# Three of four sums of weight blocks by accumulating transfers, one by VectorE, in a two-branch decoder layer

## What was changed

The order of a pair's operands, the place of the sums and the banks of the partial results are changed. P's block (`chain`) and the block beside it (`other`) get buffers of their own, loaded ahead, and P runs in the middle of the pair before. VectorE makes one sum (`chain + other`, for U). GpSimd issues three transfers that add a weight block from memory onto such a buffer: W's onto `chain` after U's split, Z's onto `chain` after W's split, V's onto `other` after the first sum. The signs of two token sums change with it. P, W and V accumulate in one bank (`sum_b`), which ScalarE copies out after each of the three. The raw blocks have a ring of four instead of six; 19 blocks a pair are read instead of 16.

```diff
-LOADS = 16
-DEEP = 6
-OP_P, OP_U, OP_W, OP_Q, OP_Z, OP_V, OP_R = 0, 1, 2, 3, 4, 5, 8
-PLAIN = (6, 7, 9, 10, 11, 12, 13, 14, 15, 16, 17, 18)
-LAST_X, FIRST_Y, LAST_Y = 12, 13, 18
+LOADS = 14
+OP_Q, OP_U, OP_W, OP_V, OP_Z, OP_R, OP_P = 0, 1, 5, 7, 10, 11, 14
+PLAIN = (2, 3, 4, 6, 8, 9, 12, 13, 15, 16, 17, 18)
+RINGED = (0, 2, 3, 4, 6, 8, 9, 11, 12, 13, 15, 16, 17, 18)
+FIRST_X, LAST_X, FIRST_Y, LAST_Y = 2, 9, 12, 18
...
+            def load_chain(p):
+
+                if p >= 1:
+                    sp.wait_ge(low_split, number(p - 1, OP_Z) + 1)
+                load_block(chain, p, 0, 0).then_inc(chain_loaded, 16)
+
+            def load_other(p):
+
+                if p >= 1:
+                    sp.wait_ge(low_split, number(p - 1, OP_V) + 1)
+                load_block(other, p, 1, 0).then_inc(other_loaded, 16)
...
+            def add_block(dst, p, x, k0):
+
+                return pool.dma_start(dst.rearrange("p (k c) -> p k c", k=KS),
+                                      w_in_v[:, k0:k0 + KS, PAIR_COLS[p] + x * N:PAIR_COLS[p] + (x + 1) * N], accum_op=ALU.add)
+
+            def sum_w(p):
+
+                pool.wait_ge(low_split, number(p, OP_U) + 1)
+                add_block(chain, p, 1, KS).then_inc(chain_summed, 16)
+
+            def sum_z(p):
+
+                pool.wait_ge(low_split, number(p, OP_W) + 1)
+                add_block(chain, p, 0, KS).then_inc(chain_summed, 16)
+
+            def sum_v(p):
+
+                pool.wait_ge(other_loaded, 16 * p + 16)
+                pool.wait_ge(first_sum, p + 1)
+                add_block(other, p, 1, KS).then_inc(other_summed, 16)
...
+            sum_v(0)
+            sum_w(0)
             for c in range(KW):
+                if c % 2 == 0:
+                    sum_z(c // 2)
                 pool.wait_ge(iq_turned, c + 1)
                 spill(iq_b, iq_away, iq_spilled)
...
                 fetch(iq_x, iq_away, iq_landed)
+                if c % 2 == 0:
+                    sum_v(c // 2 + 1)
+                else:
+                    sum_w(c // 2 + 1)
+            sum_z(4)
...
                 if o == OP_P:
-                    dve.wait_ge(*loaded(first + 1))
+                    dve.wait_ge(other_loaded, 16 * p + 16)
                     dve.wait_ge(low_split, n + 1)
-                    dve.tensor_tensor(b11, b12, b11, ALU.subtract).then_inc(sums_ready, 1)
-                elif o == OP_U:
-                    dve.wait_ge(*loaded(first + 2))
-                    dve.wait_ge(low_split, n + 1)
-                    dve.tensor_tensor(b11, b22, b11, ALU.subtract).then_inc(sums_ready, 1)
-                elif o == OP_W:
-                    dve.wait_ge(*loaded(first + 3))
-                    dve.wait_ge(low_split, n + 1)
-                    dve.tensor_tensor(b11, b21, b11, ALU.subtract).then_inc(sums_ready, 1)
-                elif o == OP_Q:
-                    dve.wait_ge(sums_ready, 4 * p + 3)
-                    dve.tensor_tensor(b12, b22, b12, ALU.subtract).then_inc(sums_ready, 1)
+                    dve.tensor_tensor(chain, chain, other, ALU.add).then_inc(first_sum, 1)
...
+                    if o == OP_W:
+                        act.copy(pair_out(p, 1, 0), sum_b).then_inc(kept_b, 1)
+                    elif o == OP_V:
...
+                        act.copy(pair_out(p, 0, 1), sum_b).then_inc(kept_b, 1)
...
                 elif o == OP_W:
-                    if p >= 1:
-                        pe.wait_ge(part_ready, 3 * p)
-                    mm = terms(sum_b, slot, 0, *mixed_tokens(1), start=True, stop=True)
...
+                    pe.wait_ge(kept_b, 3 * p + 1)
+                    mm = terms(sum_b, slot, 0, *mixed_tokens(1))
+                elif o == OP_V:
+                    pe.wait_ge(kept_b, 3 * p + 2)
+                    mm = terms(sum_b, slot, 0, *mixed_tokens(2), stop=True)
```

More of the change, by code:

```diff
@@ L72 @@
 OPS = 19
-LOADS = 16
-DEEP = 6
-OP_P, OP_U, OP_W, OP_Q, OP_Z, OP_V, OP_R = 0, 1, 2, 3, 4, 5, 8
-PLAIN = (6, 7, 9, 10, 11, 12, 13, 14, 15, 16, 17, 18)
-LAST_X, FIRST_Y, LAST_Y = 12, 13, 18
-AFTER = (1, 3, 5, 6, 7, 8, 9, 10, 11, 12, 13, 14, 15, 16, 17, 18)
+LOADS = 14
[3 more added lines that the diff above has]
+FIRST_X, LAST_X, FIRST_Y, LAST_Y = 2, 9, 12, 18
+AFTER = (2, 3, 3, 4, 6, 8, 9, 9, 12, 13, 13, 15, 16, 17, 18, 18)
 FIRST = 5 * SUB
@@ L196, in scaled_of, with ring_loaded, raw_of @@
             return scaled[0][:, k:k + count] if k < 2 * KS else scaled[1][:, k - 2 * KS:k - 2 * KS + count]
[L198 to L211, removed]
-        def plain_loaded(slot, turn):
-            return raw_loaded[slot], 16 * (SUB + PAIRS * LOADS // DEEP + turn)
+        def ring_loaded(p, o):
+            m = LOADS * p + RINGED.index(o)
+            return raw_loaded[m % RING], 16 * (SUB + m // RING + 1)
+        def plain_loaded(slot, turn):
+            return raw_loaded[slot], 16 * (SUB + PAIRS * LOADS // RING + turn)
+        def raw_of(p, o):
+            if o in (OP_P, OP_U, OP_W, OP_Z):
+                return chain
+            return other if o == OP_V else raw[:, (LOADS * p + RINGED.index(o)) % RING]
         def pair_out(p, x, t):
@@ L254, in trunk @@
                   keep[:, 0, 12 * N:18 * N].rearrange("p (k s) -> p k s", s=SEQ)]
+        chain, other = (keep[:, t, 10 * N:12 * N] for t in range(T))
         mixed = keep[:, 0, 8 * N:10 * N].rearrange("p (i k s) -> p i k s", k=KS, s=P)
@@ L302, in trunk @@
         ident_ready, small_loaded = sem("ident_ready"), sem("small_loaded")
-        raw_loaded = [sem(f"raw_loaded{s}") for s in range(DEEP)]
+        raw_loaded = [sem(f"raw_loaded{s}") for s in range(RING)]
         high_split = sem("high_split")
@@ L315, in trunk @@
         mixed_ready, again_high, again_low = sem("mixed_ready"), sem("again_high"), sem("again_low")
-        sums_ready, kept_a, part_ready = sem("sums_ready"), sem("kept_a"), sem("part_ready")
+        chain_loaded, other_loaded, first_sum = sem("chain_loaded"), sem("other_loaded"), sem("first_sum")
+        chain_summed, other_summed = sem("chain_summed"), sem("other_summed")
+        kept_b, part_ready = sem("kept_b"), sem("part_ready")
         ws_loaded = sem("ws_loaded")
@@ L379, in _, with load_block @@
                     load(SUB * (2 + c) + g, g % RING, KS * g, w_in_v, I_Q + IQW * c, IQW)
+            def load_block(dst, p, x, k0):
+                return sp.dma_start(dst.rearrange("p (k c) -> p k c", k=KS),
+                                    w_in_v[:, k0:k0 + KS, PAIR_COLS[p] + x * N:PAIR_COLS[p] + (x + 1) * N])
+            def load_chain(p):
[6 more added lines that the diff above has]
+                load_block(other, p, 1, 0).then_inc(other_loaded, 16)
             sp.wait_ge(sq_done, 2 * T)
+            load_chain(0)
+            load_other(0)
             for p in range(PAIRS):
[L382 to L389, removed]
+                for i, o in enumerate(RINGED):
+                    if i == 9 and p + 1 < PAIRS:
+                        load_other(p + 1)
+                    if i == 11 and p + 1 < PAIRS:
+                        load_chain(p + 1)
+                    m = LOADS * p + i
+                    sp.wait_ge(low_split, FIRST - RING + m + 1 if m < RING else
+                               number((m - RING) // LOADS, RINGED[(m - RING) % LOADS]) + 1)
+                    x, k0 = load_place(o)
+                    load_block(raw[:, m % RING], p, x, k0).then_inc(raw_loaded[m % RING], 16)
             for c, col in enumerate(PLAIN_COLS):
                 for g in range(SUB):
-                    load(SUBN + SUB * c + g, (SUBN + g) % RING, KS * g, w_in_v, col)
+                    if c == 0 and g < RING:
+                        sp.wait_ge(low_split, SUBN - 3 + g)
+                    load(SUBN + SUB * c + g, g % RING, KS * g, w_in_v, col)
             with sp.Fori(0, 4) as j:
@@ L396, in _ @@
                         n = SUBP * b + g
-                        load(SUBP0 + 3 * SUBP * j + n, (SUBN + n) % RING, KS * g, p_v[b], N * j)
+                        load(SUBP0 + 3 * SUBP * j + n, n % RING, KS * g, p_v[b], N * j)
             sp.wait_ge(yl_ready, 12)
@@ L402, in _ @@
                 j, g = paired(n)
-                load(SUBO + n, (SUBN + n) % RING, KS * g, w_o_v, N * j)
+                load(SUBO + n, n % RING, KS * g, w_o_v, N * j)
             with sp.Fori(2, 4) as j:
                 for g in range(SUB):
-                    load(SUBO + SUB * j + g, (SUBN + g) % RING, KS * g, w_o_v, N * j)
+                    load(SUBO + SUB * j + g, g % RING, KS * g, w_o_v, N * j)
             sp.wait_ge(merge_ready, 4 * T)
@@ L489, in _ @@
                 causal(score[:, c:c + P], score_masked, QUARTERS * n)
+            sum_v(5)
+            sum_w(5)
+            sum_z(5)
+            sum_v(6)
+            sum_w(6)
+            sum_z(6)
             pool.wait_ge(mask_ready, 1)
@@ L496, in _ @@
             for h in range(HEADS):
+                if h == 5:
+                    sum_v(7)
```

(225 more changed lines are left out.)

## The computation

```python
h    = rmsnorm(x, norm_g)                       # (256, 2048)
proj = einsum('bsd,de->bse', h, w_in)           # w_in: 2048 x 18512
(a_u, a_v, a_z, b_bg, b_cg, b_x, b_z, c_q, c_k, c_v, c_z,
 i_q, i_k, i_w, g_a, g_b, g_c) = split_columns(proj)
y_a = spatial_gating(a_u, a_v, a_ws, a_b) * silu(a_z)
y_b = short_gated_conv(b_bg, b_cg, b_x, b_conv) * silu(b_z)
y_c = dsa_attention(c_q, c_k, c_v, i_q, i_k, i_w, rel_bias, 64) * silu(c_z)
m   = sigmoid(g_a)*(y_a @ p_a) + sigmoid(g_b)*(y_b @ p_b) + sigmoid(g_c)*(y_c @ p_c)
out = rmsnorm(x + m @ w_o, final_g)
```

## The kernel as it stood

| what | value |
|---|---|
| time, median of 3 runs | 1090.52 us (1087.63 to 1092.43) |
| profiled execution, its own time | 1090.73 us |
| its span in the profile | 1089.0 us |
| TensorE matmul busy | 1036.7 us (95%) |
| VectorE busy | 785.2 us (72%) |
| ScalarE busy | 526.4 us (48%) |
| GpSimd busy | 192.3 us (18%) |
| granted TensorE clock, mean | 0.986 |
| moved by the DMA queues | 227.56 MB, 209 GB/s |
| share of the DMA engines: SyncE's queue, GpSimd's queue | 57.7%, 7.4% |

### One profiled run, no edit

The page is one execution under the profiler, slowest core; times in us unless marked ns, Lnnn a source line. Parts: engine busy times, 40 slices in busy tenths (PEclk is TensorE's granted clock), DMA queues, the critical chain, the costliest instruction groups (busy, mean ns, idle before and its releaser), DMA issues.

```text
span 1089.0 us, 12591 instructions
## 1 busy us (share of the span) xinstructions
PE 1036.7 (95%) x4636; PEld 855.5 (79%) x4636; DVE 785.2 (72%) x979; ACT 526.4 (48%) x617; POOL 192.3 (18%) x276
## 2 busy tenths in 40 slices
PE   9998999999988989989899998989999999999997
PEld 7898878787767878778787877878887888888886
DVE  6468776868687786868789697877566566666455
ACT  6535544444454444546444453544345544544444
POOL 0101111111110026123232231123412001111003
PEclk9999999999999999999999999999999999999999
DMA  8767738374553837558494865748877567778663
GB/s 323 245 173 216 245 98 277 102 265 149 180 191 119 272 96 251 170 185 271 128 305 146 274 205 192 235 134 279 260 232 228 190 197 230 234 223 288 225 192 138
DMA packets 113785, 227.56 MB, mean 209 GB/s; under 512 B 9992, under 2 KB 16160, under 8 KB 113344
## 3 DMA queue, kind: packets, MB, share of 16 engines
q1 hardware_dynamic: 103680, 202.54, 57.7%
q0 software_dynamic: 9904, 23.75, 7.4%
q10 hardware_dynamic: 144, 0.52, 0.1%
HBM read 213.66 MB, written 13.12 MB: 208 GB/s over the span
## 4 chain that ended last, share of the span: by engine, by line
PE 75%; DVE 14%; ACT 5%; issue 2%; DMA 2%; POOL 1%; SPq 0%; DVEq 0%; ACTq 0%; POOLq 0%
PE psum L1515 14%; PE psum L1516 14%; PE psum L1517 14%; PE psum L1379 10%; PE psum L1381 10%; PE psum L1380 10%; DVE wl L878 5%; ACT wh L602 4%; DVE raw L887 1%; DVE raw L883 1%; DVE raw L891 1%; DMA early<-started 1%; DVE keep L1029 1%; DVE keep L887 1%; DVE keep L883 1%
## 5 line engine op out<-in xcount | busy, mean ns | idle before, releaser
L1515 PE MATMUL psum<-wh,hh 128*128 128x512 f32 x756 | 298.7, 395 | 4.7 <-DVE wl L878 4.7
L1516 PE MATMUL psum<-wl,hh 128*128 128x512 f32 x756 | 295.0, 390 | 0.0
L1517 PE MATMUL psum<-wh,hl 128*128 128x512 f32 x756 | 294.9, 390 | 0.0
L602 ACT CAST wh<-raw 128x1024 fp32r<-128x1024 f32 x175 | 183.1, 1052 | 221.7 <-PE psum L1517 131.9
L878 DVE TENSOR_TENSOR wl<-raw,wh 128x1024 fp32r<-128x1024 f32 x175 | 213.7, 1225 | 88.9 <-ACT wh L602 87.8
L866 DVE TENSOR_TENSOR wl<-raw,wh 128x1024 fp32r<-128x1024 f32 (+1 forms) x144 | 169.6, 1179 | 135.2 <-ACT wh L588 107.0
L588 ACT CAST wh<-raw 128x1024 fp32r<-128x1024 f32 x108 | 113.9, 1055 | 147.5 <-PE psum L1381 146.0
L1515 PEld LDWEIGHTS psum<-wh,hh 128*128 128x128 f32 x756 | 142.5, 188 | 37.3 <-DVE wl L878 5.4
L1517 PEld LDWEIGHTS psum<-wh,hl 128*128 128x128 f32 x756 | 142.3, 188 | 29.9
L1516 PEld LDWEIGHTS psum<-wl,hh 128*128 128x128 f32 x756 | 142.5, 188 | 29.4
L602 ACT CAST wh<-keep 128x1024 fp32r<-128x1024 f32 x91 | 95.1, 1051 | 116.7 <-PE psum L1517 70.4
(11 more groups left out here) (226 smaller groups left out, 1067.7 us busy)
## 6 DMA issues: line engine op xcount, KB each, us to landing
raw<-w_in SPq DMA_DIRECT2D x188, 512.0 KB, 5.1
keep<-w_in SPq DMA_DIRECT2D x76, 512.0 KB, 5.0
raw<-w_o SPq DMA_DIRECT2D x32, 512.0 KB, 4.3
raw<-w_in SPq DMA_DIRECT2D x24, 368.0 KB, 3.3
raw<-p_c SPq DMA_DIRECT2D x16, 512.0 KB, 3.8
raw<-p_a SPq DMA_DIRECT2D x16, 512.0 KB, 4.2
raw<-p_b SPq DMA_DIRECT2D x16, 512.0 KB, 5.0
early<-started SPq DMA_DIRECT2D x6, 768.0 KB, 11.2
```

The lines of the kernel that those rows point to most:

```text
L602: act.copy(wh[:, n % RING], src).then_inc(high_split, 1)
L1515: pe.matmul(dst, high[j], w_h[:, j], start=start and j == 0, stop=False, skip_group_check=True)
L1516: pe.matmul(dst, high[j], w_l[:, j], start=False, stop=False, skip_group_check=True)
L1517: mm = pe.matmul(dst, low[j], w_h[:, j], start=False, stop=stop and j == KS - 1, skip_group_check=True)
```

## On the chip

Change in run time: -4.2%.

The changed kernel takes 1044.65 us (median of 4 runs, 1044.18 to 1045.46) against 1091.17 us before in the same comparison: 46.5 us less, a ratio of 0.9579 (95% interval 0.9555 to 0.9603). The profiled execution took 1044.3 us, with a span of 1042.3 us against 1089.0 us.

What follows compares the result with a forecast made beforehand. The prediction took TensorE to bound the kernel, idling 35.9 us ahead of mixed-token products, mostly released by VectorE. It expected about 30 us back: 1090.5 - 30 = 1060 us, with 1050 to 1092 us in 8 of 10 cases.

Steps and rivals of the forecast that it cites:

- VectorE's chain of cast, split and sum, 3.5 us a link against 1.4 us of products, makes TensorE idle: Ahead of the products with mixed tokens: cast, split and sum take 3.5 us per special operand, its six matmuls 1.4 us.
- the sums taken off VectorE: In each pair: three of the four sums leave VectorE, 3.7 us a pair; credited within the about 30 us expected back.
- the plain operands put between: Between special operands: plain ones of twelve matmuls, 2.8 us each, hide a chain of 3.5 us.
- 35.9 us of idle time, about 30 of them back, 1060 us: Ahead of the products with mixed tokens, 14 pairs: 35.9 us idle, about 30 expected back, 1090.5 - 30 = 1060 us.
- W might still wait where GpSimd is held by a spill: W's operand in some pairs: the reason given for expecting about 30 of the 35.9 us back.
- The lower end of the range, 1050 us: Whole kernel: 1050 to 1092 us was expected in 8 of 10 cases.
- a danger for W's sum: GpSimd's queue: issue behind other work, with a transfer of some 17 us, brings W 5 us late in each pair.
- An accumulating transfer that lands within 8 to 12 us costs nothing: Weight sums by GpSimd's queue: a landing within 8 to 12 us is hidden by operands and four buffers of slack.
- a transfer of 17 us: Accumulating transfers: at some 17 us, 70 us lost against 36 won, about 1125 us; chance of slower 0.18.
- The slack was put at four operands, some 8 us: From the split of U to that of W: four operands, some 8 us, with four buffers of slack behind.

## Afterwards

### Why the prediction was right on the direction and too small on the gain

- **Main cause.** TensorE before waited, in 13 of 14 pairs, for an evacuation by VectorE that came late behind a chain of VectorE work: special operands stood next to each other, each needing a split and then a sum before the next could be cast. Leaving the sums out of the old order took the idle time ahead of the mixed products from 35.9 us to 0.3 us and the kernel to 1035.1 us. What cures it in the changed kernel is the new order, with the buffers and the bank that it needs: with plain operands between the special ones and all sums still on VectorE the kernel took 1043.9 us, as fast as the change itself (1044.65 us; ratios 0.9578 and 0.9579).
- **"VectorE's chain of cast, split and sum, 3.5 us a link against 1.4 us of products, makes TensorE idle": right.** After the change 0.5 us of the 35.9 us are left.
- **Two reasons taken as one.** The prediction credited both the sums taken off VectorE and the plain operands put between, in one term. The plain operands are enough, as the 1043.9 us show. The transfers are not enough: with the sums on them but W directly behind U the kernel took 1137.75 us in its one run, slower than before, since a transfer of some 6 us then stands in the chain in place of a sum of 1.2 us. A chain without any sum would also do in the old order (1035.1 us), but that leaves out part of the computation.
- **"35.9 us of idle time, about 30 of them back, 1060 us": the step that failed, a mis-sized term.** It counted only the idle time of one group and kept 6 us back, because W might still wait where GpSimd is held by a spill. Ahead of the mixed products, W's among them, TensorE then waited 0.5 us in all, so 35.4 us came back. Waits elsewhere fell by 5.0 us and a new one of 7.0 us came: all listed waits fell by 33.4 us, from 44.4 to 11.0. Put at nothing were the products at half rate behind the gaps (55 before, 9 after, 9.2 us) and what a gap costs beyond its idle time (some 0.24 us each, 3.8 us). Together these make 46.4 of the 46.7 us between the spans. The lower end of the range, 1050 us, lay above the measured time for that reason.
- **A new wait was not foreseen.** TensorE stood 7.0 us for the spatial gating's table, whose load stood behind an accumulating transfer in GpSimd's order. With that load issued first the kernel took 1034.5 us. GpSimd's order was named as a danger for W's sum, not for the other work in that queue. Without this wait the forecast would have been further off.
- **"An accumulating transfer that lands within 8 to 12 us costs nothing": borne out for TensorE in the pairs.** The transfers landed after 5.6 to 9.1 us (median 7.1). ScalarE waited 22.5 us in all for them, in 14 places, while TensorE's waits for a split in the pairs came to 0.2 us. The danger that was named, a transfer of 17 us that would make the kernel slower than before, did not occur. The slack was put at four operands, some 8 us; between U and W lie three plain ones of 2.8 us, which comes to the same 8 us.
- **What the transfers are worth** shows only once the table's load is out of their way: 1034.5 us (ratio to the kernel before 0.9472, on another chip) against 1043.9 us (0.9578) with VectorE's sums in the same order, 9.4 us. Part of these may be the placing of the sums in the latter, where two of them stand behind one split; that was not tried.

### What to carry to other kernels

Where a serial chain on a helper engine is longer than the work that hides it, look first at the order: put independent work between the links, and only then at moving a link to another engine. When a wait of TensorE is priced, add to the idle time what the trace shows behind it, products at half rate and a slow restart; here that was 13.0 us on top of 33.4 us. And when an in-order queue gets new work that waits, go through what stands behind it in that queue: one line moved there was worth some 10 us.

### What the runs showed of the hardware

- An accumulating transfer of 512 KB from memory, issued by GpSimd, landed after 5.6 to 9.1 us, median 7.1 us, and held GpSimd for 1.2 us; a plain load of 512 KB by SyncE's queue in the same kernel landed after 4.8 to 4.9 us (medians), the three plain transfers of 512 KB in GpSimd's queue after 7.4 and 8.3 us. The Trainium skill, "DMA: Bandwidth & Descriptors", section "Anatomy of one DMA — SWDGE (gpsimd) path", gives 2.0 us plus the bytes over 436e3 per us for transfers of this queue; an estimate from it is 3.2 us. The measured time is over twice that, with other queues busy beside it, and the fit is not given for accumulating ones.
- The granted clock did not fall after every gap of like length: before the change, one pair's wait of 2.37 us was followed by products 0.43 us apart, the next pair's wait of 2.37 us by products at the full rate. With W directly behind U, where the waits were longer, some 127 products ran at half rate and the mean granted clock was 0.959, against 0.993 for the changed kernel.
